# Splitting the modulation weights: scale half first, three blocks projected without the shift

## The chip, the cores and the metric

The kernel runs on the 8 NeuronCores of one Trainium2 chip. Each core works on one sample of the batch and there is no traffic between cores. The metric is device time in microseconds (us) of the slowest core, from one launch. TensorE does matrix products into eight PSUM banks, VectorE and ScalarE move and combine data, GpSimd does some element work and issues one DMA queue, SyncE issues another one.

## The reference

One hybrid layer over 2048 latent tokens and 256 context tokens of width 1024 per sample. What matters here is its beginning:

```
h  = layer_norm(x) * ln_in_g + ln_in_b          # 2048 x 1024, and the same for 256 context rows
shift, scale, gate = split(silu(c) @ w_ada + b_ada, 3)     # w_ada: 1024 x 3072
u  = h * (1 + scale) + shift
x_m = (u @ w_in)[:, 928:1440]                   # 512 features
xc = silu(conv3(x_m)); q, k = blockdiag(xc); v = blockdiag(x_m)
gates = [q, k, v] @ w_gate + b_gate
```

Behind it come a bidirectional chunked recurrence (mLSTM) on q, k, v and the gates, softmax attention with a rotary key over 2304 keys, an output projection and a last layer norm with residual `ALPHA * h + gate * y`. Since `u @ w` is linear, `(h*(1+scale) + shift) @ w = (h*(1+scale)) @ w + shift @ w`, and the last term is one vector of 512 numbers for all latent tokens and one for all context tokens.

## The kernel before, in words

The program is two blocks of instruction streams, written out by hand for each engine; engines wait for each other by semaphores only. The first block is the **front** (lines 200 to 660): layer norm, modulation, the x_m features, convolution, k, v and gates. The second one holds the recurrence together with the other projections, and later the attention with the output. All engines meet at the end of the front.

Tokens come in 18 tiles of 128 (tiles 0 and 1 are context). Two tiles make a pair i; **blocks** are 256 columns (block 0, context) and four times 512 columns (blocks 1 to 4, of two pairs each). A pair goes through `load` on SyncE (line 205), `statistics(i)` on VectorE (line 523), the reciprocal root on ScalarE (`rstd`) or GpSimd, `normalise(i)` on VectorE (pairs 0 to 4) or GpSimd (pairs 5 to 8), `transposes(i)` on TensorE (line 317) and `gather(i)` on ScalarE (PSUM to `uT`). `modulate(j)` on VectorE then multiplies and adds, in place, per block, with the coefficients `AB`, which need all of the shift and scale columns of `w_ada`.

There are six buffers for tiles, so tile i takes the buffer of tile i-6 when that one has been normalised. SyncE's queue brings tiles 0 to 5, then waits for the x_m weights `wxm` (line 215) before tile 6. GpSimd's queue brings `w_ada` columns 0 to 2048 in four DMAs (line 239), then `wxm` in two (line 241). Both queues feed the same 16 DMA engines.

TensorE's results of the front go through a ring of four PSUM banks, `groups` giving their order: group g can start when group g-4 has been moved out. ScalarE moves out the even ones and the convolution, VectorE the odd ones. TensorE's order is: small weights, `transposes(0..2)`, all modulation columns (`ada`), `project(0)`, `project(1)`, `conv(0)`, v of block 0, `transposes(3)`, gates and k of block 0, `transposes(4)`, then for j = 2, 3, 4 `project(j)`, `conv(j-1)`, v, gates and k, with the transposes of pairs 5 to 8 inside `project(2)` and `project(3)`. The gate columns of `w_ada` come last (line 441). GpSimd also prepares the residual of four tiles (`FRONT_MADE`, lines 296 to 303), which SyncE stores to `out`.

In the second block SyncE first loads the rotary tables (line 789); VectorE's line 1096 is the first to read them.

Of the kernel before, what the change touches and what calls it, by code (L numbers as in the profile page):

```python
# [7 lines left out]
BF16 = mybir.dt.bfloat16  # L8
# [43 lines left out]
def build_nc():  # L52
# [81 lines left out]
    mhalf = sbx(sm2, "mhalf", [128, 2])  # L134
    wxm = rope2[:].bitcast(BF16).rearrange("p (k n) -> p k n", n=512)
# [26 lines left out]
    groups = [("w", 0, i) for i in range(3)] + [("wgc", 0, 0), ("wqk", 0, 0), ("ada", 0, 0)]  # L162
    for j in range(6):
        if j < 5:
            groups += [("x", j, f) for f in range(4)]
        if j >= 1:
            groups += [("c", j - 1, f) for f in range(4)]
            groups += [("v", j - 1, f) for f in range(ntile(j - 1))]
        if j == 1 or j >= 3:
            i = 0 if j == 1 else j - 2  # L170
            groups.append(("g", i, 0))
            groups += [("k", i, f) for f in range(ntile(i))]
    groups += [("g", 4, 0)] + [("k", 4, f) for f in range(4)] + [("gate", 0, 0)]
# [3 lines left out]
    for kind, j, f in groups:  # L177
        w = "a" if kind == "c" or (kind in ("x", "k", "v") and f % 2 == 0) else "v"
        n_ev[w] += 1
        free_at.append((w, n_ev[w]))  # L180

    d_vecs, d_cc, d_bgb, d_wg, d_wxm = sem("d_vecs"), sem("d_cc"), sem("d_bgb"), sem("d_wg"), [sem("d_wxm%d" % i) for i in range(2)]
    d_wada = [sem("d_wada%d" % i) for i in range(6)]
# [8 lines left out]
    v_wbd, v_dcw = sem("v_wbd"), sem("v_dcw")  # L192
    t_ring, a_ring, v_ring = sem("t_ring"), sem("a_ring"), sem("v_ring")
# [5 lines left out]
    with nc.Block() as block:  # L199
        @block.sync  # L200
        def _(eng):
# [24 lines left out]
            for n, j in enumerate(FRONT_MADE):  # L226
                e.wait_ge(p_pre, n + 1)
                eng.dma_start(out=out_d[j * 128:j * 128 + 128, :], in_=xt[(j + 2) % 6]).then_inc(d_pre[n // 2], 16)

        @block.gpsimd  # L230
        def _(eng):
# [6 lines left out]
            for c in range(4):  # L238
                eng.dma_start(out=wadab[:, 2 * c:2 * c + 2, :], in_=wada_v[:, 2 * c:2 * c + 2, 0:2048]).then_inc(d_wada[c], 16)
# [38 lines left out]
            normalise(5)  # L278
            eng.dma_start(out=WBa[:, :, 0:416], in_=win_v[:, :, 0:416]).then_inc(d_wba, 16)
            for i in range(6, 9):  # L280
                normalise(i)
            e.wait_ge(p_xn, 8)
            e.wait_ge(t_ring, gno["ada", 0, 0] + 1)
            for i in range(2):
                eng.dma_start(out=wadag[i], in_=wada_v[:, 4 * i:4 * i + 4, 2048:3072]).then_inc(d_wada[4 + i], 16)
            e.wait_ge(d_wba, 16)
            for to, fr in SWAP:
                eng.tensor_copy(out=WBa[:, :, 416 + to:424 + to], in_=WBa[:, :, C_KR + fr:C_KR + fr + 8]).then_inc(p_watt, 1)
            e.wait_ge(d_in, 32)
            for t in (gin, bin_):  # L290
                eng.tensor_scalar(out=t, in0=t, scalar1=ALPHA, scalar2=1.0, op0=ALU.mult, op1=ALU.mult).then_inc(p_in, 1)

# [3 lines left out]
            for n, j in enumerate(FRONT_MADE):  # L296
                eng.tensor_scalar(out=x_of(j), in0=x_of(j), scalar1=nm[:, j + 2:j + 3], scalar2=stats[:, j + 2, 1:2],
                                  op0=ALU.add, op1=ALU.mult).then_inc(p_in, 1)
                e.wait_ge(v_uT, 5)
# [3 lines left out]
                eng.tensor_tensor(out=x_of(j), in0=x_of(j), in1=bin_, op=ALU.add).then_inc(p_pre, 1)  # L303

        @block.tensor
        def _(eng):
# [23 lines left out]
            def project(j):  # L330
                t0, N, c0 = xcols(j)
                e.wait_ge(v_uT, j + 1)
                for f in range(4):
# [6 lines left out]
                    if f in (1, 3) and 2 <= j < 4:  # L340
                        transposes(2 * j + 1 + f // 2)

            def conv(j):
# [3 lines left out]
                e.wait_ge(p_set, 3)  # L347
                for f in range(4):
# [57 lines left out]
            bk = bank("ada", 0, 0)  # L406
            e.wait_ge(a_scc, 1)
            for c in range(4):
                e.wait_ge(d_wada[c], 16)
                for n in range(16):  # L410
                    for k in range(2):
                        m = eng.matmul(bk[:, c * 32 + 2 * n:c * 32 + 2 * n + 2], lhsT=wadab[:, 2 * c + k, n * 128:(n + 1) * 128],
                                       rhs=scc[:, 2 * c + k, :], start=(k == 0), stop=(k == 1))
            m.then_inc(t_ring, 1)
            project(0)
            project(1)
            conv(0)
            tokens("v", 0)
            transposes(3)
            gates(0)  # L420
            tokens("k", 0)
            transposes(4)
            for j in range(2, 5):
                project(j)
                conv(j - 1)
                tokens("v", j - 1)
                if j >= 3:
                    gates(j - 2)
                    tokens("k", j - 2)
# [16 lines left out]
        def _(eng):  # L446
# [37 lines left out]
            def x_features(j):  # L484
                t0, N, c0 = xcols(j)
                for f in (0, 2):
# [3 lines left out]
                    if j in (2, 3):  # L490
                        gather(2 * j + 1 + f // 2)
# [9 lines left out]

            x_features(0)
            x_features(1)
            rstd(3, 5, 6)
            c_features(0)
            v_tokens(0)
            gather(3)
            k_tokens(0)
            gather(4)
            for j in range(2, 7):  # L510
                if j < 5:
                    x_features(j)
                if j < 6:
                    c_features(j - 1)
                    v_tokens(j - 1)
                if j >= 3:
                    k_tokens(j - 2)

        @block.vector
        def _(eng):  # L520
# [12 lines left out]
            def normalise(i):  # L533
                e.wait_ge(a_rs, 2 * i + 2 if i < 3 else 8 + 2 * ((i - 3) // 2))
# [6 lines left out]
            def modulate(j):  # L541
# [3 lines left out]
                for c in range(8):  # L545
                    m = eng.tensor_scalar(out=uT[:, c, t0:t0 + N], in0=uT[:, c, t0:t0 + N],  # L546
                                          scalar1=AB[:, jj, 0, c:c + 1], scalar2=AB[:, jj, 1, c:c + 1],
                                          op0=ALU.mult, op1=ALU.add)
                m.then_inc(v_uT, 1)
# [21 lines left out]
            normalise(2)  # L571
            e.wait_ge(p_const, 3)
            for j in range(3):
                for f in range(4):
# [3 lines left out]
            bk = done("wgc", 0, 0)  # L578
            eng.tensor_copy(out=wgc[:].rearrange("p c n -> p (c n)"), in_=bk[:, 0:128]).then_inc(v_ring, 1)
            bk = done("wqk", 0, 0)  # L580
            eng.tensor_scalar(out=wqk[:].rearrange("p h n -> p (h n)"), in0=bk, scalar1=128.0 ** -0.5, scalar2=None,
                              op0=ALU.mult).then_inc(v_ring, 1)
            bk = done("ada", 0, 0)
            av = ada[:, 0:16, :]
            bias = vecs[:, V_BADA:V_BADA + 16].unsqueeze(2).to_broadcast([128, 16, 2])
            for c in range(4):
                e.wait_ge(v_ada, c)
                m = eng.tensor_tensor(out=av, in0=bk[:, c * 32:c * 32 + 32].rearrange("p (n b) -> p n b", b=2),
                                      in1=bias if c == 0 else av, op=ALU.add)
# [1365 lines left out]
```

## Time and profile before

| what | value |
|---|---|
| device time, median of 3 runs (lowest, highest) | 650.86 us (631.53, 696.14) |
| the profiled execution: device time / span of its slowest core | 636.4 us / 634.9 us (core 6) |
| spans of the eight cores in it | 625.9, 628.2, 623.6, 627.3, 627.8, 625.0, 634.9, 625.1 us |
| TensorE / VectorE / ScalarE / GpSimd busy, share of span | 85% / 69% / 69% / 47% |
| front on core 6 | 0 to about 134 us |

The rows come from core 6. "Idle before" in brackets is how long the engine had nothing to do before a group of instructions, with the instruction that ended the wait. The granted clock is the share of TensorE's full 2.4 GHz, so 0.50 is its lower level, 1.2 GHz.

### The profile page before, as it was taken

Reading aid. Unit: us, or ns where it says so; the run is one execution under the profiler, and the core shown is the slowest. Engines: PE = TensorE matmul, PEld = TensorE weight load, DVE = VectorE, ACT = ScalarE, POOL = GpSimd, SP = SyncE. Lnnn points to the kernel's source line nnn. Section 1 sums busy time; section 2 is a strip of 40 time slices with the busy share of each in tenths; the row PEclk is TensorE's granted clock in tenths of the full one; section 3 lists DMA queues with packets and bytes.
Section 4 is the critical chain, followed back from the end, with each engine's and each line's share of the span. In section 5 each row is a group of like instructions: output and inputs, shape, how many; then the busy total and the mean of one; then the engine's idle time right before and its main releaser. Section 6 shows DMA issues by size and latency. Waiting matters only on the chain. (4 is left out here: it accounts for less than half of the span.)

```text
span 634.9 us, 16358 instructions; the slowest of 8 cores (623.6 to 634.9 us)
## 1 busy us (share of the span) xinstructions
PE 537.6 (85%) x5503; PEld 317.5 (50%) x5503; DVE 437.0 (69%) x1165; ACT 441.1 (69%) x641; POOL 298.4 (47%) x317
## 2 busy tenths in 40 slices
PE   0249489984886999999999899999999999999893
PEld 0235345562443555555555565555555555555551
DVE  1745864233787664778777875577878877788677
ACT  2031555542565764566679999999999999999862
POOL 5000266943343653131102357866776666666524
PEclk9967799978999999999999999999999999999997
DMA  8996387259200854000037633202233212112014
GB/s 168 201 162 206 137 183 123 99 63 43 42 1 2 137 34 67 2 1 2 2 76 151 126 68 107 68 2 69 100 102 101 68 58 79 66 38 68 34 35 165
DMA packets 40592, 51.68 MB, mean 81 GB/s; under 512 B 9952, under 2 KB 31456, under 8 KB 40384
## 3 DMA queue, kind: packets, MB, share of 16 engines
q1 hardware_dynamic: 24640, 36.51, 20.2%
q0 software_dynamic: 15872, 14.14, 17.0%
q8 instruction: 46, 0.75, 0.5%
q14 instruction: 34, 0.28, 0.2%
HBM read 50.90 MB, written 10.49 MB: 97 GB/s over the span
## 5 line engine op out<-in xcount | busy, mean ns | idle before, releaser
L1725 ACT ACTIVATE PT<-pair 128x1024 bf16<-128x1024 f32 x245 | 237.0, 1037 | 7.2 <-PE pair L1653 5.6
L1653 PE MATMUL pair<-Qh,Kn 128*128 128x512 bf16 x432 | 128.3, 378 | 4.1 <-DMA Kn<-Kn 2.0
L1669 PEld LDWEIGHTS pair<-VA,PT 128*128 128x128 bf16 x1960 | 87.4, 97 | 45.0 <-issue 0.5
L1669 PE MATMUL pair<-VA,PT 128*128 128x65 bf16 x1960 | 95.5, 193 | 0.0
L1677 PE MATMUL pair<-wout,ycatT 128*128 128x512 bf16 x256 | 71.0, 379 | 0.7 <-DVE uT L1783 0.7
L809 POOL TENSOR_TENSOR Vw<-Vtm,wt 128x516 bf16<-128x516 bf16 x36 | 38.1, 1062 | 68.4 <-PE pair L961 63.9
L1039 ACT ACTIVATE Cs<-Cst,Et 128x129 bf16<-128x129 f32 x128 | 41.0, 396 | 14.8 <-DVE Cst L1144 14.8
L337 PE MATMUL pair<-uT,rope 128*128 128x512 bf16 (+1 forms) x160 | 37.3, 400 | 11.4 <-DVE uT L546 11.2
L1725 ACT ACTIVATE wkv<-pair 128x1024 bf16<-128x1024 f32 x43 | 44.8, 1042 | 1.0 <-PE pair L1653 0.8
L1653 PE MATMUL pair<-Qh,Kh 128*128 128x512 bf16 x144 | 42.7, 378 | 2.3 <-PEq L783 1.1
L1653 PEld LDWEIGHTS pair<-Qh,Kn 128*128 128x128 bf16 x432 | 32.5, 97 | 23.2 <-issue 7.1
L1144 DVE SCALAR_TENSOR_TENSOR Cst<-Cst,Et,pair 128x129 f32<-128x129 f32 x136 | 38.0, 342 | 7.2 <-PE pair L951 7.2
L926 PE MATMUL pair<-uT,WBa 128*128 128x512 bf16 (+1 forms) x144 | 36.1, 400 | 5.5 <-ACT rope L1006 4.2
L822 POOL TENSOR_TENSOR wq<-rope 128x512 bf16<-128x512 f32 (+1 forms) x13 | 13.3, 1021 | 43.0 <-ACT rope L1006 38.4
L1526 POOL TENSOR_TENSOR ycatT<-uT 128x512 bf16<-128x512 f32 x16 | 18.9, 1181 | 29.2 <-DVE uT L1783 29.2
L267 POOL TENSOR_SCALAR stats<-stats 128x2 f32<-128x2 f32 x4 | 0.8, 192 | 67.3 <-DVE stats L531 67.2
L1774 DVE TENSOR_TENSOR Qh<-pair,rope 128x512 bf16<-128x512 f32 x30 | 20.6, 687 | 16.6 <-PE pair L1630 16.6
L337 PEld LDWEIGHTS pair<-uT,rope 128*128 128x128 bf16 x160 | 17.2, 110 | 29.3 <-issue 15.1
L912 PE MATMUL pair<-WBa,uT 128*128 128x512 bf16 x128 | 30.2, 379 | 0.5 <-ACT uT L1018 0.5
L489 ACT ACTIVATE xmT<-pair 128x512 bf16<-128x512 f32 (+1 forms) x10 | 5.6, 559 | 36.0 <-PE pair L337 36.0
L1135 DVE TENSOR_TENSOR S0m<-pair,tri_b 128x512 bf16<-128x512 f32 x32 | 22.0, 689 | 12.1 <-PE pair L945 11.6
L926 PE MATMUL pair<-uT,WBb 128*128 128x512 bf16 x128 | 30.2, 379 | 0.1
(268 smaller groups left out, 1182.6 us busy)
## 6 DMA issues: line engine op xcount, KB each, us to landing
ycatT<-w_ada POOLq DMA_DIRECT2D x6, 1024.0 KB, 22.0
extra<-x SPq DMA_DIRECT2D x6, 512.0 KB, 10.2
Kh<-x SPq DMA_DIRECT2D x6, 512.0 KB, 11.0
out<-uT SPq DMA_DIRECT2D x12, 256.0 KB, 2.6
uT<-x SPq DMA_DIRECT2D x10, 256.0 KB, 3.1
out<-xcT SPq DMA_DIRECT2D x10, 256.0 KB, 2.5
qnT<-x SPq DMA_DIRECT2D x4, 512.0 KB, 5.2
WBb<-w_in POOLq DMA_DIRECT2D x2, 1024.0 KB, 19.9
```

The costliest lines, as they stand in the source:

```text
L337: m = eng.matmul(bk[:, 0:N], lhsT=wxm[:, k, f * 128:(f + 1) * 128], rhs=uT[:, k, t0:t0 + N], start=(k == 0), stop=(k == 7))
L809: eng.tensor_tensor(out=Vw[n % 2][:, :, 0:129], in0=Vtm[:, ti, :, 0:129], in1=wt[:, dd, ti, :].unsqueeze(2).to_broadcast([128, 4, 129]), o ...
L912: m = eng.matmul(bk[:], lhsT=uT[:, k, t0 + f * 128:t0 + f * 128 + 128], rhs=W[:, k, :], start=(k == 0), stop=(k == 7))
L926: m = eng.matmul(bk[:, 0:N], lhsT=W[:, k, :], rhs=uT[:, k, t0:t0 + N], start=(k == 0), stop=(k == 7))
L1039: m = eng.activation(out=Cs[(n + 1) % 2][:, h, 0:129], in_=Cst[:, h, 0:129], func=AF.Copy, scale=Et[:, dd, ti, h:h + 1])
L1135: eng.tensor_tensor(out=S0m[n % 2][:], in0=bX.rearrange("p (h t) -> p h t", t=128), in1=tri_b[:, dd, :].unsqueeze(1).to_broadcast([128, 4, ...
L1144: m = eng.scalar_tensor_tensor(out=Cst[:, h, 0:129], in0=Cst[:, h, 0:129], scalar=Et[:, dd, ti, h:h + 1], in1=pupd[:, h, 0:129], op0=ALU.m ...
L1653: m = eng.matmul(SC[pair_no(g)][:, 512 * k:512 * k + 512], lhsT=KA[hp][a][:, kt * 128:kt * 128 + 128], rhs=Qh[a][:], start=True, stop=True)
L1669: m = eng.matmul(ACC[:, t, 0:65], lhsT=PT[slot_no(g)][:, k, 128 * t:128 * t + 128], rhs=VA[:, kt, 2 * hp + a, 0:65], start=(kt == 0 and t ...
L1677: m = eng.matmul(bk, lhsT=ycatT[:, k, j * 128:j * 128 + 128], rhs=wout[:, k, 512 * hf:512 * hf + 512], start=(k == 4 and j < 12), stop=(k ...
L1725: eng.activation(out=PT[slot_no(g)].rearrange("p k t -> p (k t)"), in_=SC[pair_no(g)][:], func=AF.Exp, scale=ATT_SCALE).then_inc(a_exp, 1)
L1774: m = eng.tensor_tensor(out=Qh[a][:], in0=bk, in1=rope2[:, qs], op=ALU.mult)
```

## The change

`w_ada` columns are loaded and multiplied in two halves: the scale columns (1024 to 2048) first, the shift columns later, behind `wxm` in the same queue and not before tile 9 has landed. `AB` gets its factor from the scale half. Blocks 0, 1 and 2 (`EARLY`) are modulated by the factor alone and projected; then the shift half is multiplied in the middle of `project(2)`, a small product `bx` gives the shift's part of x_m, and `shift_x` adds it to `xmT` of the three blocks ahead of their convolutions. `shift_u` adds the shift to `uT` of the same blocks later. Blocks 3 and 4 are modulated as before. Tiles 6 and up no longer wait for `wxm`. VectorE does statistics and normalisation of pairs 3 and 4 ahead of moving out block 0; the order of TensorE and GpSimd is rearranged, and the residual vectors `gin` and `bin_` are loaded at tile 15 instead of 17. The diff, cut:

```diff
+    EARLY = (0, 1, 2)
+    MADE_ORDER = (10, 12, 13, 11)
+    groups = [("w", 0, i) for i in range(3)] + [("wgc", 0, 0), ("wqk", 0, 0), ("scale", 0, 0)]
+    groups += all_of("x", 0) + all_of("x", 1) + [("x", 2, 0), ("x", 2, 1), ("shift", 0, 0), ("x", 2, 2), ("x", 2, 3), ("bx", 0, 0)]
...
         # SyncE
-            e.wait_ge(d_wxm[1], 16)
             for i in range(6, NT):
...
-                if i == 17:
-                    e.wait_ge(t_ring, gno["ada", 0, 0] + 1)
+                if i == 15:
+                    e.wait_ge(t_ring, gno["scale", 0, 0] + 1)
...
         # GpSimd
             for c in range(4):
-                eng.dma_start(out=wadab[:, 2 * c:2 * c + 2, :], in_=wada_v[:, 2 * c:2 * c + 2, 0:2048]).then_inc(d_wada[c], 16)
+                eng.dma_start(out=wadab[:, 2 * c:2 * c + 2, 1024:2048], in_=wada_v[:, 2 * c:2 * c + 2, 1024:2048]).then_inc(d_wada[c], 16)
...
+            e.wait_ge(d_xt[3], 32)
+            for c in range(2):
+                eng.dma_start(out=wadab[:, 4 * c:4 * c + 4, 0:1024], in_=wada_v[:, 4 * c:4 * c + 4, 0:1024]).then_inc(d_wada[6], 16)
...
+            normalise(5)
+            normalise(6)
+            e.wait_ge(d_in, 32)
+            for t in (gin, bin_):
+                eng.tensor_scalar(out=t, in0=t, scalar1=ALPHA, scalar2=1.0, op0=ALU.mult, op1=ALU.mult).then_inc(p_in, 1)
+            residual_of(0)
+            eng.dma_start(out=WBa[:, :, 0:416], in_=win_v[:, :, 0:416]).then_inc(d_wba, 16)
+            normalise(7)
+            normalise(8)
+            e.wait_ge(t_ring, gno["shift", 0, 0] + 1)
...
+            for n in range(1, 4):
+                residual_of(n)
...
         # TensorE
-                    if f in (1, 3) and 2 <= j < 4:
-                        transposes(2 * j + 1 + f // 2)
+                    if (j, f) == (2, 1):
+                        ada_half("shift", 0, ((6, 32),) * 4)
...
             def conv(j):
+                e.wait_ge(v_fx, min(nxt, EARLY[-1]) + 1)
...
+            def ada_half(kind, col, ready):
+                bk = bank(kind, 0, 0)
+                for c in range(4):
+                    e.wait_ge(d_wada[ready[c][0]], ready[c][1])
+                    for n in range(8):
+                        for k in range(2):
+                            m = eng.matmul(bk[:, c * 16 + 2 * n:c * 16 + 2 * n + 2], lhsT=wadab[:, 2 * c + k, col + n * 128:col + n * 128 + 128],
+                                           rhs=scc[:, 2 * c + k, :], start=(k == 0), stop=(k == 1))
+            ada_half("scale", 1024, ((0, 16), (1, 16), (2, 16), (3, 16)))
+            project(0)
+            transposes(3)
+            transposes(4)
+            project(1)
+            project(2)
+            bk = bank("bx", 0, 0)
+            e.wait_ge(v_AB, 5)
+            for f in range(4):
+                for k in range(8):
+                    m = eng.matmul(bk[:, 2 * f:2 * f + 2], lhsT=wxm[:, k, f * 128:(f + 1) * 128], rhs=Bb[:, k, :], start=(k == 0), stop=(k == 7))
+            transposes(5)
+            transposes(6)
             conv(0)
             tokens("v", 0)
+            conv(1)
+            tokens("v", 1)
             gates(0)
             tokens("k", 0)
+            project(3)
+            conv(2)
+            transposes(7)
+            tokens("v", 2)
+            gates(1)
+            tokens("k", 1)
+            transposes(8)
+            project(4)
+            conv(3)
...
         # ScalarE, behind the first three gathers
+            rstd(3, 4, 6)
+            rstd(4, 5, 8)
             x_features(0)
+            gather(3)
+            gather(4)
             x_features(1)
+            x_features(2)
+            gather(5)
+            gather(6)
             c_features(0)
             v_tokens(0)
...
         # VectorE
+            def shift_u(j):
+                for c in range(8):
+                    m = eng.tensor_scalar(out=uT[:, c, t0:t0 + N], in0=uT[:, c, t0:t0 + N],
+                                          scalar1=AB[:, jj, 1, c:c + 1], scalar2=None, op0=ALU.add)
+            def shift_x(j):
+                for f in range(4):
+                    m = eng.tensor_scalar(out=xmT[:, f, c0:c0 + N], in0=xmT[:, f, c0:c0 + N],
+                                          scalar1=bxs[:, f, jj:jj + 1], scalar2=None, op0=ALU.add)
+                m.then_inc(v_fx, 1)
...
             modulate(0)
             modulate(1)
+            statistics(3)
+            statistics(4)
+            normalise(3)
+            normalise(4)
             x_feature(0, 1)
             x_feature(0, 3)
+            statistics(5)
             x_feature(1, 1)
+            modulate(2)
             x_feature(1, 3)
+            statistics(6)
+            x_feature(2, 1)
+            ada_sum("shift", 0, 3)
...
+            eng.tensor_copy(out=Bb[:].rearrange("p c b -> p b c"), in_=AB[:, :, 1, :]).then_inc(v_AB, 1)
+            x_feature(2, 3)
+            bk = done("bx", 0, 0)
+            eng.tensor_copy(out=bxs[:], in_=bk[:, 0:8].rearrange("p (f b) -> p f b", b=2)).then_inc(v_ring, 1)
+            for j in EARLY:
+                shift_x(j)
             v_tokens(0)
+            modulate(3)
+            statistics(7)
+            v_tokens(1)
             gate_rows(0)
             k_tokens(0)
+            shift_u(0)
+            x_feature(3, 1)
+            statistics(8)
+            x_feature(3, 3)
+            v_tokens(2)
+            gate_rows(1)
+            k_tokens(1)
+            modulate(4)
+            shift_u(1)
+            x_feature(4, 1)
+            shift_u(2)
...
```

## Rows read from the trace of the kernel before

**Rows 1.** All cores: span and mean granted TensorE clock, the slowest core.
```profile
core 6: 634.9 us, clock 0.963
```

**Rows 2.** Busy time by stretch: length, busy us per engine, granted clock, DMA share, GB/s.
```profile
94.60:110.00 15.40, 14.68 (x140) 8.73 (x140) 6.89 (x17) 9.08 (x14) 9.49 (x12) 1.00 0.69 111
110.00:134.00 24.00, 21.85 (x296) 14.14 (x296) 7.95 (x17) 12.15 (x22) 20.43 (x11) 0.99 0.36 106
```

**Rows 3.** TensorE's timeline in the front: start, us, line, output<-inputs, count, idle before.
```profile
43.25 0.99 PE L412 MATMUL pair<-scc,ycatT 128*128 128x2 bf16 x32 [4.01 <-DMA ycatT<-w_ada]
...
49.00 13.40 PE L337 MATMUL pair<-uT,rope 128*128 128x256 bf16 x64 [4.75 <-DVE uT L546]
...
77.23 6.03 PE L337 MATMUL pair<-uT,rope 128*128 128x512 bf16 x16 [4.74 <-DVE uT L546]
...
94.62 3.61 PE L337 MATMUL pair<-uT,rope 128*128 128x512 bf16 x16 [1.69 <-DVE uT L546]
...
110.04 7.07 PE L337 MATMUL pair<-uT,rope 128*128 128x512 bf16 x32 [0.17 <-ACT Ktm L477]
...
131.60 1.74 PE L441 MATMUL pair<-scc,ycatT 128*128 128x2 bf16 x64 [0.39 <-ACT Ktm L477]
```

**Rows 4.** Line 241, the x_m weights: issue (durations, first and last start), landing.
```profile
L241 POOL DMA_DIRECT2D rope<-w_in x2: 903/905/907, 6.0 to 6.8; - x2
...
DMA to landing us min/median/max: 40.2/41.1/42.1
```

**Rows 5.** DMA queues, 13 to 16 us: packets, MB, their time as share of 16 engines.
```profile
q0 software_dynamic: 84, 0.34, 70.8%
q1 hardware_dynamic: 84, 0.29, 30.1%
```

**Rows 6.** DMA queues, 104 to 107 us: half rows of the modulation weights.
```profile
q0 software_dynamic: 234, 0.46, 99.5%
```

**Rows 7.** DMA queues, 46 to 48 us: the x_m weights alone.
```profile
q0 software_dynamic: 701, 0.36, 132.0%
```

**Rows 8.** VectorE's timeline in the front.
```profile
25.45 1.53 DVE L538 TENSOR_SCALAR wq<-qnT,stats 128x1024 bf16<-128x1024 f32 x2
...
46.60 4.72 DVE L546 TENSOR_SCALAR uT<-uT,AB 128x256 bf16<-128x256 bf16 x16 [0.25 <-DVE AB L599]
...
59.66 2.46 DVE L528 BATCH_NORM_STATS2 st<-qnT 128x6 f32<-128x512 f32 x4
62.04 0.40 DVE L531 BATCH_NORM_AGGREGATE stats<-st 128x2 f32<-128x12 f32 x2
...
74.32 2.65 DVE L546 TENSOR_SCALAR uT<-uT,AB 128x512 bf16<-128x512 bf16 x8
...
94.27 1.28 DVE L614 CAST Vtm<-pair 128x512 bf16<-128x512 f32 x2
```

**Rows 9.** ScalarE's timeline at the first convolution.
```profile
65.73 1.28 ACT L499 ACT_TABLE_LOAD   x1
67.02 1.57 ACT L499 ACTIVATE xcT<-pair,vecs_sb 128x256 bf16<-128x256 f32 x4
...
69.14 1.94 ACT L461 ACTIVATE uT<-pair 128x1024 bf16<-128x1024 bf16 x2
```

**Rows 10.** GpSimd's timeline: normalisation of a pair, and its last residual.
```profile
81.73 2.38 POOL L275 TENSOR_SCALAR wq<-qnT,nm,stats 128x1024 bf16<-128x1024 f32 x2 [0.24 <-POOL stats L270]
...
129.09 2.36 POOL L303 TENSOR_TENSOR qnT<-qnT,ycatT 128x1024 f32<-128x1024 f32 x1
```

**Rows 11.** Busy time by stretch behind 77 us, columns as in rows 2.
```profile
77.20:82.00 4.80, 4.77 (x12) 1.72 (x13) 2.47 (x6) 0.60 (x1) 4.25 (x7) 0.50 0.40 96
```

**Rows 12.** SyncE's timeline at the end of the front.
```profile
131.52 0.33 SPq L228 DMA_DIRECT2D out<-qnT  x1
```

**Rows 13.** VectorE's timeline in the second block, first use of the rotary table.
```profile
154.88 0.69 DVE L1096 TENSOR_TENSOR Kh<-pair,extra 32x512 f32<-32x512 f32 x1 [5.94 <-DMA extra<-rope]
```

**Rows 14.** Core 1, line 1096: idle time in front of it by cause.
```profile
  DMA extra<-rope: 2.7, 1
```

More of the change, by code:

```diff
@@ L276, in normalise, with residual_of @@
                                       op0=ALU.add, op1=ALU.mult).then_inc(p_xn, 1)
[L278 to L291, printed above, removed]
+            e.wait_ge(d_xt[3], 32)
+            for c in range(2):
+                eng.dma_start(out=wadab[:, 4 * c:4 * c + 4, 0:1024], in_=wada_v[:, 4 * c:4 * c + 4, 0:1024]).then_inc(d_wada[6], 16)
             def x_of(j):
                 return xt[(j + 2) % 6].rearrange("p (a n) -> p a n", a=2)
-            for n, j in enumerate(FRONT_MADE):
+            def residual_of(n):
+                j = MADE_ORDER[n]
                 eng.tensor_scalar(out=x_of(j), in0=x_of(j), scalar1=nm[:, j + 2:j + 3], scalar2=stats[:, j + 2, 1:2],
                                   op0=ALU.add, op1=ALU.mult).then_inc(p_in, 1)
-                e.wait_ge(v_uT, 5)
                 e.wait_ge(p_in, 2 * n + 3)
@@ L303, in _ @@
                 eng.tensor_tensor(out=x_of(j), in0=x_of(j), in1=bin_, op=ALU.add).then_inc(p_pre, 1)
+            normalise(5)
[8 more added lines that the diff above has]
+            e.wait_ge(t_ring, gno["shift", 0, 0] + 1)
+            for i in range(2):
+                eng.dma_start(out=wadag[i], in_=wada_v[:, 4 * i:4 * i + 4, 2048:3072]).then_inc(d_wada[4 + i], 16)
+            for n in range(1, 4):
+                residual_of(n)
+            e.wait_ge(d_wba, 16)
+            for to, fr in SWAP:
+                eng.tensor_copy(out=WBa[:, :, 416 + to:424 + to], in_=WBa[:, :, C_KR + fr:C_KR + fr + 8]).then_inc(p_watt, 1)
         @block.tensor
@@ L405, in _ @@
                 transposes(i)
[L406 to L413, printed above, removed]
+            def ada_half(kind, col, ready):
+                bk = bank(kind, 0, 0)
+                e.wait_ge(a_scc, 1)
+                for c in range(4):
[4 more added lines that the diff above has]
+                                           rhs=scc[:, 2 * c + k, :], start=(k == 0), stop=(k == 1))
+                m.then_inc(t_ring, 1)
@@ L430, in _ @@
+            conv(2)
[6 more added lines that the diff above has]
+            conv(3)
+            tokens("v", 3)
+            gates(2)
+            tokens("k", 2)
             conv(4)
@@ L577, in _, with ada_sum @@
                                       op0=ALU.mult).then_inc(v_dcw, 1)
[L578 to L589, printed above, removed]
-                m.then_inc(v_ada if c < 3 else v_ring, 1)
+            def ada_sum(kind, lo, n_before):
+                bk = done(kind, 0, 0)
+                av = ada[:, lo:lo + 8, :]
+                bias = vecs[:, V_BADA + lo:V_BADA + lo + 8].unsqueeze(2).to_broadcast([128, 8, 2])
+                for c in range(4):
+                    e.wait_ge(v_ada, n_before + c)
+                    m = eng.tensor_tensor(out=av, in0=bk[:, c * 16:c * 16 + 16].rearrange("p (n b) -> p n b", b=2),
+                                          in1=bias if c == 0 else av, op=ALU.add)
+                    m.then_inc(v_ada if c < 3 else v_ring, 1)
+            ada_sum("scale", 8, 0)
             e.wait_ge(v_ring, 6)
@@ L661, in build_nc @@
+            bk = done("gate", 0, 0)
+            eng.tensor_tensor(out=ada[:, 16:24, :], in0=bk[:, 0:16].rearrange("p (n b) -> p n b", b=2),
+                              in1=vecs[:, V_BADA + 16:V_BADA + 24].unsqueeze(2).to_broadcast([128, 8, 2]),
+                              op=ALU.add).then_inc(v_ring, 1)
     sm2.close()
```

135 lines of the change are left out of this document (64 added, 71 removed).

## The prediction

> **What bounds the kernel now.** I read the cores first, then busy time by stretch, the timelines of the engines, the DMA queues in short windows, and the clock. The page's chain of waits starts only at 324 us, so the front has to be read from its timelines. Core 6 is the slowest with 634.9 us [rows 1]; its execution took 636.4 us, 1.5 us around the span. I sum against 636.4, which is 2.2% under the median of the three runs shown and 0.8% over their lowest.
>
> The reader is to see three stages of the front on TensorE [rows 3]. Up to 49.0 us it waits for weights: the last quarter of the modulation columns ends an idle time of 4.01 us, and the second half of the x_m weights, issued at 6.8 us, lands 42.1 us later, at 49 [rows 4]. From 49.0 to 94.6 us it stops for VectorE: 4.74 us ahead of `project(2)`, 1.69 us ahead of `project(3)`. From 94.6 us on it is full: 14.68 of 15.4 us, then 21.85 of 24 [rows 2]. So a lead at 94.6 us would reach the end of the front one for one, unless the new order opens a gap in the last stage.
>
> **The change, part by part.**
>
> *The DMAs up to the first projection.* Both queues moved 84 packets from 13 to 16 us [rows 5]: they alternate packet for packet. A whole modulation row there takes 0.708 x 48/84 = 0.405 us of an engine, a tile's row 0.301 x 48/84 = 0.172 us. Half rows exist too, in the gate columns: 0.995 x 48/234 = 0.204 us [rows 6]. The 1024 rows save 1024 x 0.201 = 206 engine-us, which is 12.9 us over 16 engines. SyncE no longer waits for `wxm`, so tiles 6 to 11 come in as soon as pairs 0 to 2 are normalised and alternate with the weights: 6 x 128 x 0.172 = 132 engine-us, 8.3 us. Net 4.6 us: 44.4 us for the second half of the x_m weights. The ends are 36.1 (tiles cost nothing) and 49.0 (no gain); I take 45, next to the sum. Its first half lands 1040 packets sooner at 701 per 2 us [rows 7]: 42. `project(0)` starts at 42 instead of 49.
>
> *The scale product and `modulate`.* The scale columns land at 43.2 - 12.9 = 30.3 us plus about three tiles let in (4 us): 34 to 35. The product, its sums and the coefficients took 3.35 us from 43.25 to 46.60 [rows 3, 8], so blocks 0 and 1 are modulated by 38.5 + 4.7 = 43.2 us. One operation less per element is priced the same (ends 0 and 4.7 us; it is the same tile in the same shape). Half of the columns in the sums cost nothing less: they lie beside the wait for weights.
>
> *Statistics early.* VectorE then does pairs 3 and 4, 2.86 us each, and normalises them, 1.53 each [rows 8]: 52.0 us; two casts of block 0 follow that TensorE does not wait for. Its 32 transposes of 128 columns, estimated at a quarter of a 512-column matmul (7.07/32 = 0.22 us [rows 3]), end at 53.8. `project(1)` is 7.07 us: 60.9; `modulate(2)` (2.65 [rows 8]) ends just then; half of `project(2)` 3.5: 64.4. In the trace that point is 83.3 us, but there the convolution of block 0 is behind it.
>
> *The shift half.* It queues behind `wxm`: 45 us + 1024 x 0.204/16 = 13.1 us; tiles 12 to 15, freed by normalising pairs 3 and 4, alternate with it: 4 x 128 x 0.172/16 = 5.5; about 2 us from last packet to landing. That is 65.6, taken as 66. Ends: 60 (no tile in between; TensorE could use it only at 64.4) and 70 (weights at 49.0). It is TensorE's bound: it waits 1.6 us in the middle of `project(2)`.
>
> *From the shift to the first convolution.* 64 small products 1.7 us as at the gate [rows 3], the other half of `project(2)` 3.6, `bx` 0.9 (half as many), move out and copy 0.7 + 0.2, `shift_x(0)` four operations of 256 columns at most 0.33 us each, as in `modulate` [rows 8]: 1.0. The sums and `Bb` (some 2 us) lie beside the 3.6 us. `conv(0)` starts at 74.1. These new VectorE forms stand in no row; if they were free or twice as long, it would be 1 us less or more.
>
> *From there to `project(3)`.* Behind `bx` ScalarE does two gathers of 1.94, then a table load of 1.28, then the convolution's 1.57 us [rows 9]: 79.7. v of block 0 is out 0.4 us later, and only then does VectorE start `modulate(3)` 2.65, `statistics(7)` 2.86, and two casts of v of block 1, 1.28 [rows 8]. The k transposes and `project(3)` need those two banks of the ring: 87.1 us instead of 94.6, a lead of 7.5.
>
> *From `project(3)` to `project(4)`.* The trace takes 110.04 - 94.62 = 15.4 us for the same work. New is the place of `transposes(8)`, directly ahead of `project(4)`: its gather ends 1.4 us later, `modulate(4)` needs 2.65 us more and nothing covers it, with 0.2 us of signals 4.2 us. `project(4)` starts at 106.7: the lead shrinks to 3.3.
>
> *The clock.* In the trace TensorE idles up to 77.2 us, the granted clock is 0.50 behind that, its lower level of 1.2 GHz [rows 11], and the first 16 matmuls of `project(2)` take 6.03 us instead of 3.61 [rows 3]. The idle 1.69 us ahead of `project(3)` cost nothing. A stop of 4.2 us is nearest to the first: 2.4 us. Ends: 0, and 4.8 if `project(3)` starts at the lower level too. The lead is 0.9. The Trainium skill, "TensorE: Matmul & The Clock Gate", section "Why this matters for your kernels", speaks against this change: bursts of matmuls are to follow each other without idle gaps, or the clock goes back to its lower level. By that rule the 2.4 us are due; without it the sum would be 2.4 us lower.
>
> *Moved and added work that is hidden.* `shift_u` is 2.07 + 2 x 2.65 = 7.4 us and `shift_x(1,2)` 2.7 us on VectorE, which is busy 7.95 of the last 24 us and 6.89 of 15.4 before [rows 2]; without that cover each would be a microsecond for a microsecond. GpSimd now waits for `gin` and `bin_` and does one residual (about 6 us, steps as in [rows 10]) ahead of normalising pairs 7 and 8. The row vectors land at about 71, the residual ends near 79, `statistics(7)` at 85.6; pair 7 is out at 89.5 and TensorE wants it at 97, a cover of 7 us. The attention weights `WBa` come later by some microseconds, but are used only in the second block. GpSimd's other residuals end some 10 us sooner than now; TensorE's gate product ends the front in both.
>
> *The rotary table.* In the second block VectorE stands 5.94 us for it on core 6 [rows 13], on core 1 2.7 [rows 14]; the last store of a residual is issued at 131.52, just ahead of it [rows 12], and the change moves that store away. Ends: 0 and 5.9 us. I take core 1's wait, a late core with an earlier store: 3.2 us gained.
>
> **Sum:** 636.4 - 0.9 - 3.2 = 632.3 us, 0.6% faster.
>
> **The rivals.**
>
> *The lead is kept.* If the gap at `project(4)` and the lower clock cost nothing, the 7.5 us at `project(3)` reach the end, and with all of the rotary wait gone: 636.4 - 13.4 = 623.0. For it: TensorE is full behind 94.6 us [rows 2]. Against: `modulate(4)` has nothing beside it in the new order.
>
> *The shift comes late.* One semaphore holds both its DMAs, and everything of TensorE stands behind it. It decides as soon as it lands later than 66 us; each further microsecond is one at `conv(0)`. If a half row between tile rows cost as much as a whole one, it would be 12.9 us later: 645.2, slower than before. Against it: [rows 6] have a half row at half the price.
>
> *The change does not do what it says.* The tiles let in early use up what the halves free, `wxm` lands at 49.0 as now, and the shift at 70: four us worse, 636.3, no change. The tiles take 8.3 of 12.9 us already in my sum.
>
> **How the numbers follow.** Chances: forecast 0.60, lead kept 0.13, shift late 0.11, no gain in the weights 0.16. Low end: all of the rotary wait (2.7 more), no fall of the clock (2.4), the shift in time (1.6) give 625.6; the first rival reaches to 623. High end: second fall of the clock (2.4), rotary wait as now (3.2), shift at 70 (4) give 641.9; some of the late shift takes it to 645. Range 622 to 645. Two per cent, 12.7 us, is what a measurement of this kernel can tell from no change: faster needs under 623.7 (most of the first rival, 0.12), slower over 649.1 (the worse part of the second, 0.07); within 0.81.
>
> **What would show it.** Right: `project(0)` at about 42 us, TensorE's wait for a DMA in the middle of `project(2)`, a stop of about 4 us ahead of `project(4)` ended by VectorE's `modulate`, a granted clock near 0.5 behind it, `project(3)` at about 87 us, and a gate product at about 131 us. Wrong: `project(0)` at 49, the shift landing far from 66, no stop at `project(4)`, GpSimd's pairs 7 and 8 ending a wait of TensorE, or a difference behind line 1096 that the front does not explain.

## The result, and the profile after

The changed kernel took 649.47 us (median of 4 runs, lowest 648.02), the kernel before 641.83 beside it (its two undisturbed runs 631.53 and 632.8). The ratio is 1.0266 with a 95% interval of 1.0222 to 1.031: **slower**, where 632.3 us and no measurable change were forecast. On some chips one half of the cores ran at a lower clock in every run, of the kernel before too; ratios leave such runs out, and where no run was left the four cores of the other half, the undisturbed ones, are compared, without an interval.

The profiled execution took 648.02 us, with a span of 646.1 on core 0 and 641.6 to 644.4 on the others. TensorE's timeline of the front (start, duration, line, operation, count, idle before it and what ended that):

```profile
43.60 6.17 PE L347 MATMUL pair<-uT,rope 128*128 128x256 bf16 x32 [10.32 <-DMA rope<-w_in]
...
58.98 3.61 PE L347 MATMUL pair<-uT,rope 128*128 128x512 bf16 x16 [0.51 <-DVE uT L587]
69.64 1.85 PE L424 MATMUL pair<-scc,ycatT 128*128 128x2 bf16 x64 [7.04 <-DMA ycatT<-w_ada]
71.35 5.81 PE L347 MATMUL pair<-uT,rope 128*128 128x512 bf16 x16
...
80.83 1.47 PE L364 MATMUL pair<-xmT,dcw 128*128 128x256 bf16 x12 [1.09 <-DVE xmT L609]
...
92.35 8.75 PE L347 MATMUL pair<-uT,rope 128*128 128x512 bf16 x32
...
123.58 8.75 PE L347 MATMUL pair<-uT,rope 128*128 128x512 bf16 x32 [13.88 <-DVE uT L590]
...
146.82 1.74 PE L471 MATMUL pair<-scc,ycatT 128*128 128x2 bf16 x64 [0.39 <-ACT Ktm L507]
```

Line by line these are `project(0)`, the first half of `project(2)`, the shift product, the second half, `conv(0)`, `project(3)`, `project(4)` and the gate product, which answers to the last line of [rows 3]. `project(3)` starts 2.3 us sooner than on core 6 of before, but core 6 was the late one there: over the eight cores the median start is 90.8 us against 91.2, so there is hardly a lead. The gate product starts 146.82 - 131.60 = 15.2 us later (16.5 in the medians of the eight cores). Between `project(3)` and `project(4)` now lie 31.2 us instead of 15.4. Of the 15.8 us more, 13.88 are one wait for VectorE's line 590, `modulate(4)`, and 8.75 - 7.07 = 1.7 are `project(3)` at a lower clock (granted 0.80 there). `project(4)` pays the same 1.7 once more (0.80 too): -2.3 + 15.8 + 1.7 = 15.2. The other seven cores have 13.0 to 14.3 us of that wait.

VectorE's timeline at `modulate(3)` and behind it:

```profile
85.67 2.67 DVE L590 TENSOR_SCALAR uT<-uT,AB 128x512 bf16<-128x512 bf16 x8
...
111.39 11.93 DVE L590 TENSOR_SCALAR uT<-uT,AB 128x512 bf16<-128x512 bf16 x8 [2.06 <-ACT uT L491]
123.24 4.26 DVE L599 TENSOR_SCALAR uT<-uT,AB 128x512 bf16<-128x512 bf16 x8
128.98 0.69 DVE L672 CAST xmT<-pair 128x512 bf16<-128x512 f32 x1 [1.48 <-PE pair L347]
```

GpSimd's timeline beside the 11.93 us:

```profile
110.62 2.34 POOL L295 TENSOR_TENSOR extra<-extra,ycatT 128x1024 f32<-128x1024 f32 x1
112.95 1.39 POOL L290 TENSOR_SCALAR extra<-extra,nm,stats 128x1024 f32<-128x1024 f32 x1
114.49 2.34 POOL L293 TENSOR_TENSOR extra<-extra,ycatT 128x1024 f32<-128x1024 f32 x1
116.97 2.34 POOL L295 TENSOR_TENSOR extra<-extra,ycatT 128x1024 f32<-128x1024 f32 x1
119.30 1.39 POOL L290 TENSOR_SCALAR qnT<-qnT,nm,stats 128x1024 f32<-128x1024 f32 x1
120.83 2.34 POOL L293 TENSOR_TENSOR qnT<-qnT,ycatT 128x1024 f32<-128x1024 f32 x1
```

The same eight multiply-adds, 2.67 us as `modulate(3)`, take 11.93 as `modulate(4)`, while GpSimd works without a pause at its residuals. Taken one by one (minimum, median and maximum in ns):

```profile
L590 DVE TENSOR_SCALAR uT<-uT,AB x8: 401/1423/2570, 111.4 to 120.8; 128x512 bf16<-128x512 bf16 x8
```

0.40 us is the price of an undisturbed one. The longest, 2.57, is about that of one undisturbed at its pipelined pace (2.67/8 = 0.33) plus one whole residual step of GpSimd (2.34). Read one by one, six of the eight operations end 0.14 or 0.15 us behind the end of a GpSimd instruction: at 113.11, 114.48, 116.97, 119.46, 120.83 and 123.32, where GpSimd's end at 112.96, 114.34, 116.83, 119.31, 120.69 and 123.17. The other two, each directly behind one that was let go, take 0.40. So an operation of VectorE stands until GpSimd's instruction is over, a one-input step (1.39 us) as well as a two-input one. In the kernel before, the residuals and `modulate(4)` never met, and its trace says why:

```profile
101.84 1.20 POOL L297 TENSOR_SCALAR extra<-extra,nm,stats 128x1024 f32<-128x1024 f32 x1
108.05 2.36 POOL L301 TENSOR_TENSOR extra<-extra,ycatT 128x1024 f32<-128x1024 f32 x1 [5.01 <-DVE uT L546]
```

GpSimd stood 5 us inside its first residual until `modulate(4)` was done. That wait, `e.wait_ge(v_uT, 5)` on line 299, orders no data of the residual: its three steps touch row tiles, statistics and row vectors that `modulate` does not write. The change dropped it.

The rest of the profile: behind the gate product core 0 takes some 4 us less than core 6 of before (the span grew by 11.2, not 15.2). VectorE's line 1182, the first reader of the rotary tables as line 1096 was [rows 13], waits for TensorE and no longer for a DMA (busy us and mean ns; idle us and what ended it):

```profile
L1182 DVE TENSOR_TENSOR Kh<-pair,extra 32x512 f32<-32x512 f32 x4 | 2.8, 689 | 4.9 <-PE pair L1012 4.8
```

But this gain is core 6's alone. From the start of the gate product to the end of the span the other seven cores of before took 497.1 to 499.0 us, core 6 503.3; after the change it is 496.8 to 499.7 on all eight.

### The profile page after: what moved, and what is told of

It is laid out like the page before. It is cut to its first block and busy times, and to the rows that moved or that the text cites. A ratio compares the mean times of both kernels' runs of the same rounds, so it can differ in the third digit from the quotient of the medians.

```text
span 646.1 us, 16488 instructions; the slowest of 8 cores (641.6 to 646.1 us)
## 1 busy us (share of the span) xinstructions
PE 540.2 (84%) x5535; PEld 317.1 (49%) x5535; DVE 458.9 (71%) x1207; ACT 441.2 (68%) x643; POOL 301.2 (47%) x319
## 5 line engine op out<-in xcount | busy, mean ns | idle before, releaser
L347 PE MATMUL pair<-uT,rope 128*128 128x512 bf16 (+1 forms) x160 | 40.1, 419 | 24.8 <-DVE uT L590 13.9
L998 PE MATMUL pair<-WBb,uT 128*128 128x512 bf16 x128 | 31.7, 393 | 0.0
L1763 PEld LDWEIGHTS pair<-wout,ycatT 128*128 128x128 bf16 x256 | 21.5, 97 | 16.8 <-issue 1.1
## 6 DMA issues: line engine op xcount, KB each, us to landing
Kh<-x SPq DMA_DIRECT2D x6, 512.0 KB, 15.4
```

The lines of the kernel that those rows point to most:

```text
L347: m = eng.matmul(bk[:, 0:N], lhsT=wxm[:, k, f * 128:(f + 1) * 128], rhs=uT[:, k, t0:t0 + N], start=(k == 0), stop=(k == 7))
L998: m = eng.matmul(bk[:], lhsT=uT[:, k, t0 + f * 128:t0 + f * 128 + 128], rhs=W[:, k, :], start=(k == 0), stop=(k == 7))
L1763: m = eng.matmul(bk, lhsT=ycatT[:, k, j * 128:j * 128 + 128], rhs=wout[:, k, 512 * hf:512 * hf + 512], start=(k == 4 and j < 12), stop=(k ...
```

## The experiments

Three accounts of the loss are set against each other. **Theory A:** GpSimd's residuals slow VectorE's multiply-adds; that, the uncovered `modulate(4)` and the low clock behind it are the loss. **Rival B:** the gate weights, issued just ahead of the residuals, or their traffic, do it. **Rival D:** the split itself costs something that no order takes back.

### The wait alone, in the kernel before

```diff
             for n, j in enumerate(FRONT_MADE):
...
-                e.wait_ge(v_uT, 5)
                 e.wait_ge(p_in, 2 * n + 3)
```

> The kernel before with one line gone: GpSimd's residual steps no longer wait for the last modulate (v_uT 5). Theory A (GpSimd's residual steps hold up VectorE's modulate when both run): modulate(4) goes from 2.7 us to 8 to 12 us, project(4) starts 6 to 9 us later, ratio to the kernel before 1.008 to 1.016. Rival B (modulate(4) is slowed in the changed kernel by the gate weights that land meanwhile, or by something else of the new order): modulate(4) stays at 2.7 us, ratio 1.00.

Measured: 640.11 us, ratio 1.0153 (1.0131 to 1.0175). VectorE's timeline:

```profile
102.66 10.71 DVE L545 TENSOR_SCALAR uT<-uT,AB 128x512 bf16<-128x512 bf16 x8 [1.79 <-ACT uT L460]
113.29 1.27 DVE L613 CAST Vtm<-pair 128x512 bf16<-128x512 f32 x2
115.23 0.42 DVE L626 COPY Ktm<-pair 128x512 bf16<-128x512 bf16 x1 [0.53 <-PE pair L380]
...
120.65 0.69 DVE L607 CAST xmT<-pair 128x512 bf16<-128x512 f32 x1 [4.15 <-PE pair L336]
```

TensorE's:

```profile
114.11 1.86 PE L380 MATMUL pair<-ident_b,xcT 128*128 128x128 bf16 x16 [7.66 <-DVE Vtm L613]
115.77 8.23 PE L336 MATMUL pair<-uT,rope 128*128 128x512 bf16 x32
```

One line taken out of the old kernel, nothing else of the change: `modulate(4)` goes from 2.68 to 10.71 us and TensorE stops 7.66 us for the eviction (the move out of PSUM) behind it. Here too each delayed operation ends 0.14 or 0.15 us behind one of GpSimd's. In this kernel the weights are not halved and nothing is corrected, so neither is needed for the slowing. The moves out of PSUM beside the same residuals keep their 0.69 and 0.42 us.

### The wait put back into the changed kernel

In the first kernel the later residuals wait for `modulate(4)`, in the second for the last `shift_u`:

```diff
             def residual_of(n):
                 j = MADE_ORDER[n]
...
+                if n:
+                    e.wait_ge(v_uT, 5)      # second kernel: e.wait_ge(v_fu, 3)
                 e.wait_ge(p_in, 2 * n + 3)
```

As in the kernel before, the wait stands behind a residual's first step.

> The changed kernel with that wait put back for residuals 1 to 3. Theory A: modulate(4) falls from 11.9 to 2.7 us and TensorE's stop ahead of project(4) from 13.9 to 4 to 5 us; but the residual steps then meet shift_u(1) and shift_u(2), which take 8 to 12 us each, and VectorE's moves of block 4 come late, so only part of the 9 us is kept: ratio 1.005 to 1.020. Rival B: modulate(4) stays near 12 us, ratio 1.027.

Measured: 644.71 us, 1.0215 (1.0181 to 1.0248), just over the range. The timelines, first GpSimd's:

```profile
114.36 4.10 POOL L295 TENSOR_TENSOR extra<-extra,ycatT 128x1024 f32<-128x1024 f32 x1 [6.29 <-DVE uT L592]
```

VectorE's:

```profile
111.48 2.67 DVE L592 TENSOR_SCALAR uT<-uT,AB 128x512 bf16<-128x512 bf16 x8 [2.06 <-ACT uT L493]
114.08 2.18 DVE L601 TENSOR_SCALAR uT<-uT,AB 128x512 bf16<-128x512 bf16 x8
120.72 0.69 DVE L674 CAST xmT<-pair 128x512 bf16<-128x512 f32 x1 [4.46 <-PE pair L349]
121.32 7.75 DVE L601 TENSOR_SCALAR uT<-uT,AB 128x512 bf16<-128x512 bf16 x8
```

And TensorE's:

```profile
129.82 1.38 PE L366 MATMUL pair<-xmT,dcw 128*128 128x512 bf16 x3 [3.81 <-DVE xmT L674]
```

`modulate(4)` is cured, but the residuals now meet `shift_u(2)`, 7.75 us instead of 2.18, and TensorE waits 3.81 us for the eviction queued behind it. It goes both ways: VectorE was already in `shift_u(1)`, which keeps its 2.18 us, and GpSimd's step, begun at 114.36, took 4.10 us instead of 2.34: it ends 2.2 us behind the last operation of `shift_u(1)`, at 116.26.

> The changed kernel with residuals 1 to 3 waiting for the last shift_u (v_fu 3), so that no residual step runs beside modulate(4) or a shift_u. Theory A: modulate(4) and shift_u(1) at 2.7 us, stop ahead of project(4) 4 to 5 us, ratio 1.008 to 1.014, that is 8 to 11 us faster than the changed kernel. Rival B: modulate(4) near 12 us, ratio 1.027.

Measured: 641.14 us, 1.0172 (1.0148 to 1.0196), again above the range. TensorE's timeline:

```profile
114.23 9.65 PE L349 MATMUL pair<-uT,rope 128*128 128x512 bf16 x32 [4.63 <-DVE uT L592]
...
138.37 1.74 PE L473 MATMUL pair<-scc,ycatT 128*128 128x2 bf16 x64 [0.39 <-ACT Ktm L509]
142.94 1.86 PE L1014 MATMUL pair<-uT,WBa 128*128 128x256 bf16 x8 [2.82 <-PEq L204]
```

No multiply-add behind `project(3)` is slowed now, and what is left is the stop that was forecast: 4.63 us ahead of `project(4)` (4.2 in the sum), then 9.65 us for what takes 7.07, 2.6 of clock (2.4 in the sum). The excess over the expectation is at the end: GpSimd's last residual ends at 140.72, after the gate product, and the second block starts 2.82 us behind that product instead of 0.76 in the first kernel.

### The gate weights out of the way

```diff
-            for i in range(2):
-                eng.dma_start(out=wadag[i], in_=wada_v[:, 4 * i:4 * i + 4, 2048:3072]).then_inc(d_wada[4 + i], 16)
             for n in range(1, 4):
                 residual_of(n)
...
+            for i in range(2):
+                eng.dma_start(out=wadag[i], in_=wada_v[:, 4 * i:4 * i + 4, 2048:3072]).then_inc(d_wada[4 + i], 16)
```

> The changed kernel with GpSimd's two DMAs of the gate weights issued behind the residuals instead of ahead of them, so that nothing of w_ada lands while modulate(4) runs; the residual steps stay where they are. Theory A: modulate(4) still 11 to 12 us, ratio 1.024 to 1.030. Rival B: modulate(4) near 2.7 us, 9 us faster than the changed kernel, ratio about 1.012.

Measured: 649.22 us, 1.0303 (1.0273 to 1.0334). `modulate(4)` took 12.74 us and TensorE's stop was 14.29, both a little more than in the changed kernel, and the ratio is at the upper end of what theory A said. The DMA engines were busy for a share of 0.20 of that stretch, against 1.03 beside the 11.93 us of the changed kernel and 1.06 beside the 2.68 us of the kernel before: traffic does not go with the slowing. Rival B falls.

### The DMAs ahead of the first projection

SyncE's wait for `wxm` put back into the changed kernel, and taken out of the kernel before:

```diff
             eng.dma_start(out=bgb[:], in_=bgate_d.partition_broadcast(128)).then_inc(d_bgb, 16)
+            e.wait_ge(d_wxm[1], 16)
             for i in range(6, NT):
```

> The changed kernel with SyncE's wait for the x_m weights ahead of tile 6 put back. If the queues alternate packet for packet, the x_m weights land near 37 instead of 44 to 47 us and project(0) starts at about 39 (bound by the coefficients); tiles 6 to 9 land 6 to 9 us later, the shift at 64 to 70; ratio 1.020 to 1.035, about as the changed kernel, since the shift and modulate(4) bind later. If tiles and weights do not slow each other, project(0) stays at 43 to 44 us.

> The kernel before without SyncE's wait for the x_m weights ahead of tile 6, nothing else. If the queues alternate, modulation and x_m weights land 6 to 8 us later, project(0) starts at 54 to 57 instead of 47 to 49 us, and the stop ahead of project(2) shrinks: ratio 1.000 to 1.012. If they do not slow each other, project(0) stays at 47 to 49 and the stop ahead of project(2) goes: ratio 0.990 to 0.997.

Measured, the slowest undisturbed core: 652.1 us against 630.9 of the kernel before (1.034), and 638.5 against 630.9 (1.012). TensorE in the changed kernel with the wait:

```profile
36.67 6.20 PE L348 MATMUL pair<-uT,rope 128*128 128x256 bf16 x32 [3.92 <-DVE uT L588]
...
50.26 11.48 PE L348 MATMUL pair<-uT,rope 128*128 128x512 bf16 x48
69.68 1.85 PE L425 MATMUL pair<-scc,ycatT 128*128 128x2 bf16 x64 [7.95 <-DMA ycatT<-w_ada]
```

And in the kernel before without it:

```profile
54.92 11.98 PE L336 MATMUL pair<-uT,rope 128*128 128x256 bf16 x64 [7.02 <-DMA rope<-w_in]
```

These lines are core 0's. Over cores 0 to 3, `project(0)` starts 4 to 7 us later with the tiles let in in the changed kernel (36.67 to 38.68 against 42.40 to 43.60) and 5 to 9 us later in the kernel before, as alternating queues would have it. In the kernel before the stop ahead of `project(2)` did not shrink, against the expectation (5.16 us on core 0 with and without the tiles). And the changed kernel gains nothing from its earlier `project(0)`: on core 0 `project(1)` starts at 50.26 and the shift product at 69.68, about as with the tiles let in (51.40, 69.64). On cores 1 to 3 both come later, at 54.6 to 55.0 instead of 50.3 to 52.6 and at 72.1 to 75.3 instead of 65.1 to 66.7. So letting the tiles in early delays the weights, and in the changed kernel it still does not lose.

### The order undone, step by step

First kernel: the later residuals wait for `modulate(4)`, ahead of all three steps; `transposes(7)` and `(8)` and their gathers stand inside `project(3)` again; VectorE's order is

```diff
+            statistics(7)
             x_feature(2, 3)
...
             for j in EARLY:
                 shift_x(j)
+            statistics(8)
             v_tokens(0)
             modulate(3)
-            statistics(7)
...
             shift_u(0)
             x_feature(3, 1)
-            statistics(8)
+            shift_u(1)
             x_feature(3, 3)
+            shift_u(2)
+            modulate(4)
             v_tokens(2)
```

Second kernel: SyncE also holds the last row tiles back until the shift half has landed, `if i == 14: e.wait_ge(d_wada[6], 32)`.

> The changed kernel with its late stage rearranged: residuals 1 to 3 wait for modulate(4); all three shift_u stand ahead of modulate(4); transposes and gathers of pairs 7 and 8 are back inside project(3), so that modulate(4) runs beside conv(2), v, gates and k; statistics(7) and (8) move ahead of moving out v. Theory A with the prediction's own steps: modulate(4) at 2.7 us, no stop ahead of project(4), no fall of the clock there, project(3) 2 us sooner; of the 16 to 17 us that the change cost, 15 to 18 come back, ratio 0.990 to 1.005. Rival (the late stage is bound by something else, such as the stop for the shift or the clock): a stop of 4 us or more is left somewhere behind project(3), ratio 1.008 or more.

> As b1_after_reorder, and SyncE holds tiles 14 and up until the shift weights have landed. If the queues alternate packet for packet, the shift half lands about 3 us sooner (two tiles less beside it), TensorE's stop in the middle of project(2) falls from 5 to 2 us or so and its clock stays up behind it: 2 to 5 us faster than b1. If the landing of the shift is not slowed by the tiles, no difference from b1.

Both were run again on another chip, beside a third one, in which GpSimd's first residual also waits for `modulate(3)`, and `modulate(3)` stands directly behind `shift_x`:

> The changed kernel with its second half put back in order: GpSimd's residuals from the second on wait for modulate(4); transposes(7) and (8) stand inside project(3) again; shift_u stands ahead of modulate(4), between evictions. Theory A (GpSimd's residuals on VectorE's multiply-adds, plus the stop and the low clock ahead of project(4), are the whole loss): 0.995 to 1.003 of the kernel before. Rival D (the split itself, its added correction operations and halved DMAs, costs something that no order takes back): 1.008 or more.

> The same, and SyncE holds the last two row tiles back until the shift half of the modulation weights has landed. If the tiles alternate with the shift half packet for packet and TensorE waits for it, the shift product starts 3 to 7 us sooner (about 62 us instead of 65 to 69) and 2 to 4 us of it reach the end: 0.990 to 0.997 of the kernel before. If the shift half is not what TensorE waits for, as the first of the three.

> The second of the three, and GpSimd's first residual also waits, for modulate(3), which now stands directly behind shift_x and ahead of the evictions of v and of statistics(8). Theory A (VectorE's multiply-adds of bfloat16 are slowed wherever GpSimd's residual runs beside them): modulate(3), 5.6 to 5.9 us in that kernel, is 2.7, project(3) starts some 3 us sooner (about 83 us instead of 86) and 2 to 3 us reach the end: 0.985 to 0.992 of the kernel before. If the 5.9 us have another cause, or TensorE then waits for normalised pair 7 or 8: within 0.002 of the second.

Undisturbed cores, median of the slowest of them over the runs, in us:

| kernel | one chip | before | another chip | before |
|---|---|---|---|---|
| order undone | 629.7 | 630.9 | 627.9 | 628.7 |
| and the tiles held | 627.6 | 630.9 | 625.6 | 628.7 |
| and `modulate(3)` forward | | | 627.7 | 628.7 |

All four values lie in the ranges that were expected of theory A and of the alternation. With the order undone the loss is gone, and rival D with it: the split with all its corrections costs what the old scheme costs (0.998, 0.999). Holding the tiles gives 0.995 twice, the only version here ahead of both kernels by more than 0.2%, and it came out alike on both chips; but it has no interval. The first kernel changes the residuals' wait, TensorE's order and VectorE's order at once, so their shares are not told apart by it. In the kernel with the tiles held TensorE does not stop ahead of `project(4)`, and the shift product starts at 61 to 63 us (core 0 of the first chip):

```profile
62.25 1.74 PE L430 MATMUL pair<-scc,ycatT 128*128 128x2 bf16 x64 [1.28 <-DMA ycatT<-w_ada]
...
103.46 7.07 PE L351 MATMUL pair<-uT,rope 128*128 128x512 bf16 x32
...
125.02 1.74 PE L475 MATMUL pair<-scc,ycatT 128*128 128x2 bf16 x64 [0.39 <-ACT Ktm L511]
```

On the same core of the kernel without the hold these three stand at 69.43, 106.73 and 128.28. The third kernel missed (0.998, where 0.985 to 0.992 was expected): `project(3)` did start at 81 to 84 us instead of 84 to 88, but stood in its middle for GpSimd's pair 7, which is queued behind the first residual (TensorE on core 7):

```profile
81.35 3.61 PE L350 MATMUL pair<-uT,rope 128*128 128x512 bf16 x16
89.39 1.05 PE L338 MATMUL pair<-ident_b,kvnT 128*128 128x128 bf16 x16 [4.42 <-POOL kvnT L281]
90.28 5.30 PE L350 MATMUL pair<-uT,rope 128*128 128x512 bf16 x16
```

A last kernel normalises pairs 7 and 8 ahead of that residual:

```diff
             normalise(6)
+            normalise(7)
+            normalise(8)
             e.wait_ge(d_in, 32)
...
             residual_of(0)
...
-            normalise(7)
-            normalise(8)
```

> The kernel with modulate(3) pulled forward and the last row tiles held back, and GpSimd normalises pairs 7 and 8 ahead of the scaling of the residual's row vectors and of the first residual, as the kernel before does. There TensorE stood 4 us in the middle of project(3) for pair 7, behind that residual, and the clock fell. Theory A: no multiply-add of modulate(3) is slowed (2.7 us instead of 4.2), no stop in project(3), project(4) some 4 to 6 us sooner (about 97 to 99 us); the gate product then waits for nothing else, and 0.985 to 0.993 of the kernel before comes out. If GpSimd's residuals become the end of the front (they need some 19 us behind modulate(4)), or the second block takes the lead back: 0.994 to 1.000.

Measured: 627.9 us against 628.8 of the kernel before (the slowest undisturbed core, 0.999); no gain, and by a cause that none of the expectations names. `modulate(3)` is 2.66 us at last and pair 7 is in time, but the residual, moved again, meets `shift_u(0)` and `shift_u(1)`, and TensorE stops 2.98 and 2.20 us for the evictions behind it (VectorE on core 1):

```profile
88.68 7.21 DVE L602 TENSOR_SCALAR uT<-uT,AB 128x512 bf16<-128x512 bf16 x8
95.81 0.68 DVE L675 CAST xmT<-pair 128x512 bf16<-128x512 f32 x1
```

## Why the prediction was wrong

**The step that failed** is "Moved and added work that is hidden", in its sentence "GpSimd's other residuals end some 10 us sooner than now; TensorE's gate product ends the front in both." The sooner end was seen and counted as nothing, because nobody waits for it. What runs beside them in their new place was not asked: `modulate(4)`, then `shift_u(1)`, on which TensorE waits. The same was missed for the first residual: by the prediction's own times it ends near 79 us and `shift_x(0)` stands at 73 to 74. The Trainium skill, "SBUF — State Buffer", section "Who interferes with whom", has the rule: VectorE's `tensor_scalar` can enter a mode that uses a port pair shared with GpSimd, whoever issues first keeps it for the whole instruction, and the other stands. The trace agrees: 2.57 us for a 0.33 us operation beside one of 2.34, and 4.10 for GpSimd's where VectorE came first. By that rule, as an estimate, each of the eight operations could lose up to a residual step: 2.65 us [rows 8] to 2.65 + 8 x 2.36 [rows 10] = 21.5 us. The measured 11.93 lies in the middle. It would have been a rival of the slower side, with GpSimd's 5 us wait in front of line 301 as its row.

On core 0 the gate product was forecast at 131.60 - 0.9 = 130.7 us and started at 146.82, 16.1 later: 5.2 of it had come by `project(3)`, 9.7 are the stop ahead of `project(4)`, 1.0 the clock. So the slowing of `modulate(4)` is the largest part, and the lead that did not come about is the second.

The other steps:

- *First projection:* 43.60 us on core 0 and 42.0 to 43.1 on the others, 42 forecast. The size of the tiles' share, taken from alternating packets, fits.
- *Shift half:* product at 69.64 on core 0, 65.1 to 68.0 on the others, 66 forecast; the stop was 7.04 (2.9 to 6.3), not 1.6. It was sized from one packet stream with nothing beside it but four tiles. Holding the tiles brings it to 61 to 63 us, and some 2 us of that reach the end (629.7 to 627.6, 627.9 to 625.6).
- *Clock behind that stop:* left out of the sum. The second half of `project(2)` took 5.81 us, not 3.6.
- *`shift_x`:* 4.17 us for its three blocks (3.7 forecast), 4.02 to 7.16 over the cores: GpSimd's first residual is beside it. Of these only the first block's four operations were in the sum, with 1.0 us; they took 2.2 on core 0 and 4.7 on core 7, and `conv(0)` waits for them. In the kernel with the tiles held it is 2.99 where they do not meet.
- *Lead at `project(3)`:* 92.35 instead of 87.1. `conv(0)` starts 6.7 us late (80.83 instead of 74.1): 3.6 from the landing, 2.2 from the clock, the rest mostly from `shift_x`; 1.5 of it is made up behind. Of the 7.5 us forecast, 0.4 is left in the medians of the eight cores.
- *Stop ahead of `project(4)`:* seen, in the right place and ended by the right instruction, but 13.88 us instead of 4.2. Of that, 9.3 is the slowing of `modulate(4)` (11.93 - 2.67); the kernel without it has 4.63.
- *Clock behind it:* 1.7 us here, 2.6 in that kernel, 2.4 forecast. `project(3)` paid 1.7 as well, which was in the high end of the range and not in the sum. The granted clock was 1.00 ahead of this stop and of the one for the shift, and 0.80 and 0.61 behind them. By the Trainium skill, "TensorE: Matmul & The Clock Gate", section "Why this matters for your kernels", the clock goes back when idle gaps part the bursts of matmuls; the rows agree, at both stops.
- *Rotary table:* its wait is gone (4.9 us of idle time there, 4.8 of it for TensorE), 3.2 of 5.94 forecast. But in the kernel before only cores 1, 4 and 6 waited for the table at all (2.7, 2.9 and 5.94 us), and the other five stood there 4.3 to 4.5 us for TensorE, as all eight do now (4.0 to 4.8). Core 6 apart, the kernel gained nothing there.
- *Base:* the sum started from core 6, the outlier of that execution: the other seven spans were 623.6 to 628.2. Terms that core 6 alone could win, as most of its rotary wait, were counted for the kernel; the undisturbed runs beside the changed kernel took 632 us, so 632.3 would have been no gain at all.

## What to carry to other kernels

A wait that orders no data may be keeping two engines apart. Before removing it, or before letting work on GpSimd start sooner "because nothing waits for it", list what VectorE does in the new place, and whether TensorE waits for that. Moving GpSimd's share to yet another place met the next multiply-add (twice here) or the end of the front (once); what worked was to put VectorE's work ahead of it, together with the wait and TensorE's old order.

## What the runs showed of the hardware

- Multiply-adds of VectorE from SBUF to SBUF (bfloat16, 128x512, 0.33 us each) beside GpSimd's two-input float32 steps (128x1024, 2.34 us): eight took 7.2 to 12.7 us instead of 2.2 or 2.7, where the steps ran beside most of them. In the five kernels with such a group, read on one core of each, all operations that took over 0.5 us, but one, ended 0.14 or 0.15 us behind the end of one of GpSimd's arithmetic instructions. GpSimd's own steps took 2.34 to 2.47, and 4.10 where VectorE was first; its one-input steps went from 1.20 to 1.39 and held VectorE up too (operations of 1.13 us).
- Evictions from PSUM beside the same steps did not change (0.69 us for 128x512 float32, 0.42 for bfloat16).
- The scaling of two row vectors on GpSimd, one input each, also slowed `modulate(3)`: 4.20 us instead of 2.66 in the kernel with `modulate(3)` forward.
